# VectorE's order in a loop step: the next queries' choice and the keys' norm product

**Profile.** The page is one execution under the profiler, slowest core; times in us unless marked ns, Lnnn a source line. Parts: engine busy times, 40 slices in busy tenths (PEclk is TensorE's granted clock), DMA queues, the critical chain, the costliest instruction groups (busy, mean ns, idle before and its releaser), DMA issues. The chain is left out here.

```text
span 796.7 us, 14298 instructions; the slowest of 8 cores (760.6 to 796.7 us)
## 1 busy us (share of the span) xinstructions
PE 679.7 (85%) x4911; PEld 531.4 (67%) x4911; DVE 407.3 (51%) x623; ACT 299.1 (38%) x530; POOL 367.7 (46%) x329
## 2 busy tenths in 40 slices
PE   3551999769998888999999998786969999998998
PEld 1141843547665665666666665455859999998998
DVE  1200376546545566656555554335565767687320
ACT  1121457623131333222333332224656666654330
POOL 0000220045456765657666666542536666753430
PEclk9875999689999999999999999687979999998999
DMA  8996102144676555766666656434534555544640
GB/s 256 328 305 190 51 21 85 54 172 152 207 238 218 165 170 189 245 205 237 213 212 212 212 159 212 119 120 151 196 108 145 188 190 174 180 146 146 194 139 21
DMA packets 39449, 137.96 MB, mean 173 GB/s; under 512 B 7746, under 2 KB 10690, under 8 KB 35412
## 3 DMA queue, kind: packets, MB, share of 16 engines
q1 hardware_dynamic: 24660, 101.83, 38.5%
q0 software_dynamic: 10400, 34.09, 14.5%
q10 hardware_dynamic: 4320, 1.14, 0.7%
HBM read 131.08 MB, written 5.95 MB: 172 GB/s over the span
## 5 line engine op out<-in xcount | busy, mean ns | idle before, releaser
L124 POOL TENSOR_TENSOR k_w_lo<-k_raw,k_w_hi 128x1024 fp32r<-128x1024 f32 (+1 forms) x47 | 111.4, 2375 | 66.3 <-ACT k_w_hi L116 66.3
L116 ACT ACTIVATE k_w_hi<-k_raw 128x1024 fp32r<-128x1024 f32 (+1 forms) x76 | 78.1, 1035 | 61.1 <-PE f_pB L1397 47.4
L1395 PE MATMUL f_pB<-a_in_parts,k_w_hi 128*128 128x264 f32 x312 | 90.3, 289 | 0.6 <-PEq L755 0.6
L1396 PE MATMUL f_pB<-a_in_parts,k_w_hi 128*128 128x264 f32 x312 | 89.1, 286 | 0.0
L1397 PE MATMUL f_pB<-a_in_parts,k_w_lo 128*128 128x264 f32 x312 | 89.1, 285 | 0.0
L1219 POOL DMA_INDIRECT a_vpage<-in_cache_v,a_page_rows x64 | 65.1, 1017 | 24.4 <-issue 17.0
L1219 POOL DMA_INDIRECT a_kpage<-in_cache_k,a_page_rows x64 | 63.1, 986 | 24.3 <-issue 15.5
L1126 DVE TENSOR_TENSOR_SCAN s_left<-s_go,s_seed 128x516 f32<-128x516 f32 (+1 forms) x51 | 63.7, 1298 | 16.9 <-ACT s_go L1043 12.9
L124 DVE TENSOR_TENSOR k_w_lo<-k_raw,k_w_hi 128x1024 fp32r<-128x1024 f32 (+1 forms) x29 | 45.8, 1583 | 46.0 <-ACT k_w_hi L116 46.0
L1027 ACT ACTIVATE s_ksq<-s_kraw 128x512 f32<-128x512 f32 x16 | 10.1, 631 | 144.4 <-DVE s_kraw L1144 144.4
L1395 PEld LDWEIGHTS f_pB<-a_in_parts,k_w_hi 128*128 128x128 f32 x312 | 59.5, 191 | 1.0 <-issue 0.9
(11 more groups left out here) (337 smaller groups left out, 1691.3 us busy)
## 6 DMA issues: line engine op xcount, KB each, us to landing
k_raw<-in_w_up SPq DMA_DIRECT2D x44, 512.0 KB, 4.0
k_raw<-in_w_ada SPq DMA_DIRECT2D x16, 1024.0 KB
k_raw<-in_x_slots SPq DMA_DIRECT2D x16, 512.0 KB
k_raw<-in_x_rows SPq DMA_DIRECT2D x16, 512.0 KB, 8.7
k_raw<-in_w_down SPq DMA_DIRECT2D x16, 512.0 KB, 4.3
p_wkv<-in_w_kv SPq DMA_DIRECT2D x4, 1024.0 KB, 17.9
k_raw<-in_w_out SPq DMA_DIRECT2D x8, 512.0 KB, 5.3
k_raw<-in_w_down SPq DMA_DIRECT2D x8, 384.0 KB, 3.7
```

Source lines behind the costliest of these rows:

```text
L116: act.activation(k["w_hi"][:, u % SPLIT, 0:n], k["raw"][:, u % RAW, 0:n], ACT.Copy).then_inc(k["stream"]["hi_ready"], 1)
L124: eng.tensor_tensor(k["w_lo"][:, u % SPLIT, 0:n], k["raw"][:, u % RAW, 0:n], k["w_hi"][:, u % SPLIT, 0:n], ALU.subtract).then_inc(done, 1)
L1395: pe.matmul(to[:, 0:wide], wh, hi[:, kt, :], start=start, stop=False)
L1396: pe.matmul(to[:, 0:wide], wh, lo[:, kt, :], start=False, stop=False)
```

**Starting point.**

| | before |
|---|---|
| time, median of 3 runs | 800.69 us (798.85 to 807.47) |
| the profiled execution: its own time | 798.3 us |
| the profiled execution: span of the slowest core | 796.7 us |
| spans of cores 0 to 3 | 783.0, 786.0, 778.5, 796.7 us |
| spans of cores 4 to 7 | 761.7, 762.7, 760.6, 761.3 us |
| busy: PE, VectorE, ScalarE, GpSimd | 679.7, 407.3, 299.1, 367.7 us |

**Computes.**

```python
h = rms_norm(x, norm1_g) * (1 + scale1) + shift1
q, k, v, u, vg = jnp.split(h @ w_in, ...)
q = rms_norm(q.reshape(bsz, t, H_SB, HEAD_DIM), q_norm_g)
k = rms_norm(k.reshape(bsz, t, H_SB, HEAD_DIM), k_norm_g)
...
z = einsum('bqhd,bkhd->bhqk', q_blk, k) * HEAD_DIM ** -0.5 + sb_bias
log1m = where(mask, log_sigmoid(-z), 0.0)
suffix = lax.cumsum(log1m, axis=3, reverse=True)
between = concatenate([suffix[..., 1:], zeros_like(suffix[..., :1])], axis=-1)
a = where(mask, exp(log_sigmoid(z) + between), 0.0)
out = einsum('bhqk,bkhd->bqhd', a, v)
```

**Modification.** In steps 1 to 6 the choice of the next queries moves from the start of VectorE's step (ahead of the keys' evacuation) to its end (ahead of the modulation's sum). In steps 1 to 15 the keys' norm product moves from behind the third scan and the product of its weights to a place between the first scan and the second. No instruction is added or taken out.

```diff
--- before.py
+++ after.py
@@ -1111,6 +1111,11 @@
                 acc = k["mod_acc"][:, j // KT, :]
                 dve.tensor_tensor(acc, acc, pV[:], ALU.add).then_inc(ada_added, 1)
 
+            def norm_keys(j):
+                dve.wait_ge(k_inverted, j + 1)
+                view = kraw[:].rearrange("p (h e) -> p h e", e=HD)
+                dve.tensor_tensor(view, view, k_rstd[:].unsqueeze(2).to_broadcast([P, H, HD]), ALU.mult).then_inc(kn_ready, 1)
+
             def scan(s):
                 if s:
 
@@ -1124,6 +1129,8 @@
                     back = lambda t: t[:, UNITS[u], :].rearrange("p h q -> p (h q)")[:, ::-1]
                     dve.wait_ge(go_ready, 3 * s + u + 1)
                     dve.tensor_tensor_scan(back(left), back(go), back(seed), 0.0, ALU.mult, ALU.add).then_inc(scanned, 1)
+                    if u == 0 and s + 1 < NPROJ:
+                        norm_keys(s + 1)
                 dve.wait_ge(scanned, 3 * s + 3)
                 dve.wait_ge(stop_ready, 3 * s + 3)
                 x = stop[:, UNITS[2], 0:P]
@@ -1134,8 +1141,6 @@
                     dve.wait_ge(v_done, j)
                     split_lower(dve, at, j + 1)
                     sum_tokens(dve, at, j + 1)
-                    if dual(j + 1):
-                        choose(j + 1)
                 if j < NPROJ:
                     dve.wait_ge(k_done, j + 1)
                     dve.wait_ge(x_inverted, j + 1)
@@ -1154,10 +1159,8 @@
                     for b, bank in enumerate((pV, pK)):
                         dve.wait_ge(mod_turned, b + 1)
                         add_turned(dve, k, bank[:], b + 1).then_inc(mod_ready, 1)
-                if j < NPROJ:
-                    dve.wait_ge(k_inverted, j + 1)
-                    view = kraw[:].rearrange("p (h e) -> p h e", e=HD)
-                    dve.tensor_tensor(view, view, k_rstd[:].unsqueeze(2).to_broadcast([P, H, HD]), ALU.mult).then_inc(kn_ready, 1)
+                if j == 0:
+                    norm_keys(0)
                 if 2 <= j < KEPT + 1:
                     dve.wait_ge(sums_done, j - 1)
                     keep_first(j - 1)
@@ -1172,8 +1175,9 @@
                     dve.tensor_copy(wT[:, 512:1024], pZ[1][:]).then_inc(wT1_ready, 1)
                     dve.wait_ge(w_turned, 3 * j)
                     dve.tensor_copy(wT[:, H * P:H * P + 2 * P], pX[:, XB_W:XB_W + 2 * P]).then_inc(wTx_ready, 1)
+                if dual(j + 1):
+                    choose(j + 1)
                 if j == 0:
-                    choose(1)
                     dve.wait_ge(filled, 7)
                 if j < LATE:
                     add_piece(j)
```

**Outcome.** The kernel now needs 0.6% less time.

The changed kernel takes 790.87 us (median of 20 runs, 785.77 to 846.66); the kernel before takes 797.4 us (20 runs, 790.1 to 847.34). The ratio is 0.994, with a 95% interval of 0.9915 to 0.9965: 0.6% or 4.8 us, where 1.6% was forecast. Ratios leave out disturbed runs, and single cores are compared at about the same granted clock unless the text gives another.

A forecast was written before the change was run, and what follows sets the result against it. TensorE was taken to bound the loop. Its 16.3 us of waits for the keys' norm product, less about 3 us given back, made 13 us, from 800.7 to about 788 us, with a range of 780 to 798.

The forecast's parts named there:

- The wait that the change removes: TensorE's turn of the keys, 200 to 520 us: idle 16.3 us, all ended by the keys' norm product; nearly all goes.
- together: VectorE's step: evacuation some 5 us earlier and norm product freed of about 3.7 us, over 8 us against two to three waited.
- so nearly all of the 16.3 us goes: TensorE's turn of the keys, 200 to 520 us: nearly all 16.3 us of idle time for the norm product disappears.
- give-back: Last step with keys, where TensorE projects no values: the turn of the weights waits instead, 2 to 3 us.
- the net sum: Whole kernel: 16.3 us less about 3, so 13 us, from 800.7 to about 788 us.
- milder rival: Whole kernel: transfers keep half of the gain and the time is 794 us; no chance of its own given.
- faster by over 1%: Whole kernel: outcome given a chance of 0.68, against 0.27 for within 1% and 0.05 for slower by over 1%.

**Why the prediction was right in the mechanism and wrong in the size.**

On every chip the four cores of one die ran later than those of the other, before the change and after it. They are called the late die and the quick die here, and the two odd cores of the late die, of which one sets the kernel's time, the two latest cores. "The loop" is the time from the first evacuation of turned keys to the last.

**The wait that the change removes: right.** The forecast was that TensorE waits for the keys' norm product because the choice of queries holds back the keys' evacuation and three scans stand ahead of the product, and that nearly all of this wait goes. In the loop of a quick core it went from 14.5 us to 1.3 us, and on the two latest cores from 16.1 and 16.3 us to 0.9 and 2.9. In the last step with keys the turn of the weights waited 1.5 us on the quick core, where 2 to 3 were forecast.

**Which half does it: not told apart in the forecast.** Both causes were said to go "together". On the quick die, with the choice moved alone, 3.7 of the 14.5 us were left. With the norm product moved alone 1.3 us were left, but TensorE then waited 8.8 us for the weights' products and 4.3 us for the values' evacuation, and the core's span was 760.9 us against 761.3. Its delay of two scans costs what it saves as long as the evacuation is late. At a granted clock of 0.90 in the loop the choice alone made the loop 4 to 5 us shorter, the norm product alone about 2, and both (with fewer loads) 6.5. On the late die the halves were not told apart.

**The step that failed: "so nearly all of the 16.3 us goes" was taken for time of the kernel.** The only give-back in the sum was 3 us, in the last step with keys. The die that sets the time gave back more, and in most steps. Means over its two latest cores, before and after, in the loop: wait for the norm product 16.2 to 1.9 us; idle with no releaser in the profile, nearly all in the scores' small matmuls, 7.9 to 14.8 us; waits behind the delayed scans 0 to 3.5 us. So 14.3 us went and 10.4 came back. The loop took 321.3 us before and 319.0 after, 2.3 less, and the kernel as a whole gained 4.8 us (ratio 0.994, 0.9915 to 0.9965). The main cause of the small result is this: on the late die the time given free in one part of the step is lost in the next, where the scores took 4.32 us a step instead of 3.88.

**The quick die: more than the forecast, for a second reason.** It went from 761 to 745 us, 16 us where the net sum said 13. Its loop lost 18.7 us (305.4 to 286.7), of which the wait was 13.2. Before the change each of three or four waits on a core there ended in 3.4 us at half the granted clock (0.50 from 261 to 264 us, behind 2.25 us of idle); after it there was no such stretch, and the loop's mean granted clock rose from 0.980 to 0.997. By half of 3.4 us for each of three, that is an estimate of 5.1 of the 5.5 us that are left. The sum had no term for this. On the two latest cores this did not happen (0.970 and 0.975 before, 0.981 and 0.973 after), as the two had five and four such stretches before and have three and four after.

**What the new idle is not.** The first suspicion, which the prediction also had as its milder rival ("transfers keep half of the gain", 794 us), was transfers. With the loop's traffic cut from about 200 to 71 GB/s the change was still worth 15 to 19 us on the quick die and 0 to 6 us on the two latest cores. Nor is it the number of small matmuls: with 4 instead of 16 of them for the samples' scores, the change was worth 10 to 14 us on the quick die and nothing on the core that sets the time. Nor is it a wait for a semaphore, by the code: most of the idle falls between two matmuls of one group, which wait for none. It falls at nearly the same places of the program on different cores of the late die (in the samples' scores at 204 us, in the projection at 224 us, in the scores at 270 us on cores 5 and 7), once or twice in most steps, and the quick die, with the same program in the same execution, has 0.2 to 0.5 us of it.

The Trainium skill, "Runtime: NRT & Kernel Launch", section "Instruction fetch mechanics", says that an engine's instructions are fetched in blocks of 16 KiB by a DMA queue of their own, and that this stays mostly hidden. The profile agrees on the size, as one instruction queue moved 0.67 MB in 41 packets of 16 KB each (queue, packets, MB, share):

```profile
q8 instruction: 41, 0.67, 0.3%
```

It moved the most of the two instruction queues, and TensorE has most of the instructions, so it is taken for TensorE's. Its packets speak against a late fetch: between 178 and 485 us they took a median of 1.03 and 0.95 us on the two latest cores and 1.00 to 1.03 on the quick die, and none of the 35 idle stretches over 0.3 us on cores 5 and 7 ended less than 2 us after the end of a packet.

**What is left open.** The cause of this idle is not shown. One rival was not tried: the recording. In all ten profiled executions the late die is the one whose semaphore updates are incomplete in the record (in the execution before 5,486 to 5,874 of some 7,000, against 6,989 to 6,998 on the quick die; most are missing on the two latest cores). Every execution on record lists spans and clocks of its cores, so none shows how the two dies compare without recording.

**The base.** The forecast started from a median of 3 runs, 800.7 us; over 20 runs it is 797.4 us. That the time of 790.9 us lies close to the forecast 788 comes in part from this, and is luck. The move measured is under half of the one forecast, and "faster by over 1%", held to be the likeliest, did not come.

**What to carry to other kernels.**

Take an engine's wait from the slowest core only together with the same wait on a core of the other die. The cores before the change already differed by up to 36 us with one program, and idle time with no releaser, 6 to 9 us on the two latest cores and 0.3 or less on the other die, was the sign that a wait removed there might be filled from elsewhere. Look also at the granted clock behind a wait: where it falls, the wait costs more than its length. And count the records of a core before reading "no releaser", as those of the slowest cores were incomplete here. In an engine that executes in order, put first what waits for the latest event of others: moving a 1.2 us job that waited 5 us for the scores out of the way of the keys did most of the work here. The second reordering added nothing by itself at the higher clock and some 2 us at the lower one.

**What the runs showed of the hardware.**

- One die of each chip ran the same program later than the other, at the same granted clock: die 0 on two of the three chips of the experiments, die 1 on the third, by 14 to 30 us, most on the odd cores (789.8 and 794.0 us against 778.2 and 779.8 on the even ones, 764 on the other die). In every profiled execution the late die was also the one with incomplete records (4,639 to 5,964 semaphore updates a core against 6,915 to 7,000). Which is the cause of the other, if either, no run shows.
- The granted clock fell to half at the end of short idle times: on core 5 before, at 237, 261, 285 and 309 us, for 3.4 us each, where TensorE had waited 2.6, 2.25, 2.3 and 2.25 us. After the change, on core 0, no such stretch lies between 179 and 465 us.
- A granted clock of 0.81 came in pairs of cores, and cost as much as the change brings. In one execution, with the change and few transfers, cores 0 and 1 had it for about 149 us outside the loop and took 762.4 and 762.5 us (mean clock 0.905 and 0.901); cores 2 and 3 of the same die had none of it and took 747.7 and 743.8 us (0.938 and 0.940).
- Signals of TensorE seemed to reach others late on the late die. On core 3 before, the last modulation matmuls of a step are recorded from 336.86 us for 1.07 us, but VectorE's sum and the next load, which both wait for them, began at 345.24 and 345.14 us; in 11 of 16 steps the sum began over 2 us behind their recorded end. On core 5 of the quick die it began 0.1 to 0.6 us behind it in every step.
- Two VectorE instructions, each with two inputs, were recorded longer in step 4 where a product of GpSimd had begun just before them, and both ended 0.55 us behind that product: the last scan took 1.52 us there before the change and 0.66 after it, the keys' product with the roots 0.69 us before and 1.51 us where it now stands. The two orders took about the same in all. Why was not tested.
